# Neighbourhood attention: the bias is added on TensorE instead of VectorE

**Profile.** How to read it: one execution, slowest core, us unless ns; L and a number is a source line. 1 busy time by engine, 2 the same in 40 slices (tenths; PEclk the granted TensorE clock), 3 DMA queues, 4 the chain that set the end, 5 groups by cost and what they waited for, 6 DMA issues and landing times.

```text
span 2931.3 us, 44027 instructions
## 1 busy us (share of the span) xinstructions
PE 2828.8 (97%) x17694; PEld 2492.6 (85%) x17694; DVE 2013.9 (69%) x3397; ACT 1281.7 (44%) x2121; POOL 339.3 (12%) x380
## 2 busy tenths in 40 slices
PE   7999999998999999999999989999999999999998
PEld 6888898666888889888897889999979999887898
DVE  7789956555687656788655775666656689767764
ACT  4222244354422224222245565565455554645653
POOL 0000011322100001000011110022102210300100
PEclk8999999899999999999999999999999999999999
DMA  6666522011455534556432234455425579653453
GB/s 245 222 223 230 201 85 94 29 51 43 145 201 208 212 125 158 201 205 210 145 113 80 72 130 151 149 176 174 164 81 172 187 277 327 199 155 101 137 187 115
DMA packets 141194, 467.63 MB, mean 160 GB/s; under 512 B 27024, under 2 KB 29200, under 8 KB 140480
## 3 DMA queue, kind: packets, MB, share of 16 engines
q1 hardware_dynamic: 125440, 408.20, 41.2%
q0 software_dynamic: 15552, 56.63, 5.5%
HBM read 463.73 MB, written 1.05 MB: 159 GB/s over the span
## 4 chain that ended last, share of the span: by engine, by line
PE 80%; DVE 11%; ACT 5%; issue 2%; DMA 2%; POOL 1%; SPq 0%; ACTq 0%; DVEq 0%; POOLq 0%
PE bank L2657 24%; PE bank L2658 24%; PE bank L2659 24%; DVE sb_split_low L2061 3%; DVE sb_h_low L2148 1%; DMA sb_raw<-weights 1%; PE bank L2929 1%; PE bank L3100 1%; PE bank L2948 1%; DMA sb_ada_mlp<-ada 1%; DVE sb_temp L2075 1%; PE bank L2889 1%; DVE sb_x_res L2264 1%; DVE sb_temp L2142 1%; ACT sb_temp L1966 1%
## 5 line engine op out<-in xcount | busy, mean ns | idle before, releaser
L2657 PE MATMUL bank<-sb_h_high,sb_split_high 128*128 128x256 f32 (+1 forms) x3464 | 1116.6, 322 | 39.5 <-DVE sb_h_low L2156 16.5
L2658 PE MATMUL bank<-sb_h_low,sb_split_high 128*128 128x256 f32 (+1 forms) x3464 | 1097.8, 317 | 0.0
L2659 PE MATMUL bank<-sb_h_high,sb_split_low 128*128 128x256 f32 (+1 forms) x3464 | 1097.1, 317 | 0.0
L1646 ACT ACTIVATE sb_split_high<-sb_raw 128x1024 fp32r<-128x1024 f32 x620 | 646.4, 1051 | 306.6 <-PE bank L2659 286.2
L2061 DVE TENSOR_TENSOR sb_split_low<-sb_raw,sb_split_high 128x1024 fp32r<-128x1024 f32 x620 | 758.6, 1232 | 21.6 <-ACT sb_split_high L1646 21.5
L2657 PEld LDWEIGHTS bank<-sb_h_high,sb_split_high 128*128 128x128 f32 x3464 | 666.7, 192 | 100.9 <-issue 17.7
L2658 PEld LDWEIGHTS bank<-sb_h_low,sb_split_high 128*128 128x128 f32 x3464 | 667.8, 193 | 40.8
L2659 PEld LDWEIGHTS bank<-sb_h_high,sb_split_low 128*128 128x128 f32 x3464 | 667.0, 193 | 40.7
L2075 DVE CUSTOM_DVE_ANT_0 sb_temp<-sb_ada_ffn,sb_cond_ffn 128x1024 bf16<-128x1024 f32 x364 | 429.7, 1220 | 25.1 <-DMA sb_ada_ffn<-ada 16.0
L2657 PE MATMUL bank<-sb_hidden_high_ffn,sb_split_high 128*128 128x512 f32 (+1 forms) x830 | 280.4, 338 | 0.0
L2659 PE MATMUL bank<-sb_hidden_high_ffn,sb_split_low 128*128 128x512 f32 (+1 forms) x830 | 279.2, 336 | 0.0
(11 more groups left out here) (329 smaller groups left out, 3498.2 us busy)
## 6 DMA issues: line engine op xcount, KB each, us to landing
sb_raw<-weights SPq DMA_DIRECT2D x620, 512.0 KB, 3.4
sb_ada_ffn<-ada SPq DMA_DIRECT2D x114, 512.0 KB, 4.6
sb_ada_ffn<-ada POOLq DMA_DIRECT2D x90, 512.0 KB, 3.8
sb_ada_mlp<-ada POOLq DMA_DIRECT2D x18, 512.0 KB, 5.6
sb_ada_mlp<-ada SPq DMA_DIRECT2D x18, 512.0 KB, 5.9
sb_cond_ffn<-cond SPq DMA_DIRECT2D x3, 1024.0 KB, 5.4
sb_na_raw<-na_rpb SPq DMA_DIRECT2D x32, 96.0 KB, 6.8
sb_x_res<-tokens SPq DMA_DIRECT2D x4, 512.0 KB, 7.7
```

The costliest lines, as they stand in the source:

```text
L1646: do.activation(m.high[s % HIGHS][:, :], m.raw[s % RAWS][:, :], identity).then_inc(*act.mark("split_high", s))
L2657: do.matmul(out, ah, bh, start=start and j == 0, stop=False)
L2658: do.matmul(out, ah, bl, start=False, stop=False)
L2659: last = do.matmul(out, al, bh, start=False, stop=stop and j == len(terms) - 1)
```

**Timings so far.**

| what | before |
|---|---|
| median of 3 runs | 2935.95 us (2933.18 to 2937.01) |
| the profiled execution's own time / its span | 2933.31 us / 2931.3 us |
| TensorE products busy, whole span | 2828.8 us (97%) |
| VectorE busy, whole span | 2013.9 us (69%) |
| attention stretch, 2600 to 2702 us: TensorE / VectorE / ScalarE busy | 94.38 / 80.71 / 56.13 us of 102 |
| granted TensorE clock in that stretch | 0.98 |

**Computes.**

```python
def row_step(args):                       # one row of 64 queries
    ...
    bias = jnp.take(rpb_cols, dr, axis=1)...                  # [heads, 64, 4 * 64]
    s_lat = jnp.einsum('bqhd,bkhd->bhqk', q_row, k_strip) * scale + bias
    s_lat = jnp.where(mask, s_lat, -jnp.inf)
    s_ctx = jnp.einsum('bqhd,bkhd->bhqk', q_row, kc) * scale
    p = jax.nn.softmax(jnp.concatenate([s_ctx, s_lat], -1), axis=-1)
    return jnp.einsum('bhqk,bkhd->bqhd', p, jnp.concatenate([vc, v_strip], 1))
```

**Patch.** VectorE no longer adds the bias. TensorE leaves the accumulation of the latent half of each bank open, and then multiplies the identity with the slice of the bias tile into the same half: one more float32 product of 128 x 128 with 128 x 256 for each head and unit, 32 in all. It waits for the bias tile before it; VectorE's maximum now waits for that product.

```diff
--- before.py
+++ after.py
@@ -1151,7 +1151,7 @@
     "weigh_copy", "ml_masked", "ml_weighted", "ml_den", "even_mean", "even_root", "even_rstd",
     "even_scaled", "even_normed", "swish", "decay_act", "decay_dve", "decay_pool", "factor_act", "factor_dve",
     "factor_pool", "keys_copy", "inner_masked", "state_dve", "gla_copy", "gla_scaled", "gla_normed", "mla_scaled",
-    "uq_out", "uk_out", "weights", "na_bias", "na_biased",
+    "uq_out", "uk_out", "weights", "na_bias",
 )
 
 
@@ -2546,7 +2546,7 @@
     def pair_max(kind, u, n):
         col = m.cols[u % 6]
         for c in range(2):
-            dve.wait_ge("na_biased" if kind == "na" else "scored", (kind, u, c))
+            dve.wait_ge("scored", (kind, u, c))
             do.tensor_reduce(col[:, c:c + 1], m.bank[(2 * u + c) % 3][:, 0:n], AX.X, ALU.max, negate=True).then_inc(
                 *dve.mark("maxed", (kind, u, c)))
 
@@ -2564,17 +2564,10 @@
             raw, bias = [t[:, :].rearrange("p (m n) -> p m n", n=GRID_W) for t in (m.na_raw[hd % 4], m.na_bias[hd % 4])]
             dve.wait_ge(f"rpb{hd % 4}", (hd, 1))
             if pair >= 2:
-                dve.wait_ge("na_biased", ("na", 2 * pair - 3, c))
+                dve.wait_ge("scored", ("na", 2 * pair - 3, c))
             do.tensor_tensor(bias, raw[:, ::-1, ::-1], mask, ALU.add).then_inc(*dve.mark("na_bias", hd))
 
     def na_scores(u):
-        at = (2 - 2 * (u % 2)) * GRID_W
-        for c in range(2):
-            hd, bank = 2 * (u // 2) + c, m.bank[(2 * u + c) % 3]
-            dve.wait_ge("na_bias", hd)
-            dve.wait_ge("scored", ("na", u, c))
-            do.tensor_tensor(bank[:, LAT], bank[:, LAT], m.na_bias[hd % 4][:, at:at + NX_TOK], ALU.add).then_inc(
-                *dve.mark("na_biased", ("na", u, c)))
         pair_max("na", u, T)
 
     def pair_normalise(kind, u, n):
@@ -3122,16 +3115,20 @@
         wait_for_tile(pe, "na_q", tile)
         wait_for_tile(pe, "cna_k", tile)
         wait_for_tile(pe, "na_k", tile)
+        at = (2 - 2 * qt) * GRID_W
         for c in range(2):
             free((2 * u + c) % 3)
         for part in range(2):
             for c in range(2):
                 bank, rows = (2 * u + c) % 3, slice(HD * c, HD * c + HD)
-                last = do.matmul(m.bank[bank][:, COLS[part]], m.na_q[rows, tile, qt * P:(qt + 1) * P], m.na_k[part][rows, NA_K + tile, :],
-                                 start=True, stop=True)
-                if part:
-                    last.then_inc(*pe.mark("scored", ("na", u, c)))
-                    read[bank] = "exped", ("na", u, c)
+                do.matmul(m.bank[bank][:, COLS[part]], m.na_q[rows, tile, qt * P:(qt + 1) * P], m.na_k[part][rows, NA_K + tile, :],
+                          start=True, stop=part == 0)
+        for c in range(2):
+            hd, bank = 2 * tile + c, (2 * u + c) % 3
+            pe.wait_ge("na_bias", hd)
+            do.matmul(m.bank[bank][:, LAT], m.C("ident"), m.na_bias[hd % 4][:, at:at + NX_TOK], start=False, stop=True).then_inc(
+                *pe.mark("scored", ("na", u, c)))
+            read[bank] = "exped", ("na", u, c)
 
     work = {"warm": warm, "sum": sum_of_squares, "rstd_spread": rstd_spread, "first_square": first_square, "ada_block": ada_block, "mean_sum": mean_sum, "near_sum": near_sum, "near_sums": near_sums, "small_sum": small_sum, "up": up, "down": down, "fm": fm,
             "out": out, "tm": tm, "forget": forget, "rope": rope, "da_scores": da_scores, "da_turn": da_turn,
```

**Outcome.** Run time stayed within half a per cent, up by 0.28%.

The changed kernel took 2943.53 us (median of 8 runs, 2941.03 to 2946.39), against 2936.48 us before (8 runs, 2933.18 to 2939.29): a ratio of 1.0028, 95% interval 1.0018 to 1.0038, so about 7 us slower.

The account below looks back on a forecast made before the run. The prediction took TensorE to be nearly as full as VectorE and to become the limit in the early turns. It summed 14.4 us of products less 9.4 us of payback to +5 us, so 2941 us, range 2931 to 2949 us.

Parts of the forecast that it names:

- Size of the work: On TensorE: 32 plain float32 identity products of 256 columns at 0.45 us each, 14.4 us more work, nothing running beside them.
- Payback by waits that vanish: On TensorE: all 7.4 us of recorded waits gone and about 2 us of small gaps, 9.4 us together.
- the 2 us: On TensorE: small gaps hidden under modelled ends, such as 0.5 us ahead of the sums in a turn of 7.41 us.
- What pays: In the loop: VectorE, 13.6 us lighter, should no longer keep TensorE waiting, which pays for the identity products.
- the relief: On VectorE: 32 bias adds of 426 ns dropped, 13.6 us; about 0.7 us less per turn where VectorE sets the pace.
- Where the turns grow: Early turns, full projection pieces: TensorE becomes the limit and turns grow; last turns, half pieces: VectorE's relief roughly pays.
- The way to a clear loss: Chain of scores, maximum, exponential: the identity adds latency, waits stay, the whole 14.4 us stands, 2950 us; no separate chance given.

**Why the predicted time held, and half of its reason did not.**

**The main cause.** The change puts 32 plain float32 products of 0.48 us, 15.5 us, on TensorE, which was already nearly full in the attention loop, and so makes TensorE the engine that sets the loop's length. The 15 turns of the loop, from the first unit's exponential to the last one's, went from 88.9 to 93.0 us, and the kernel from 2936.5 to 2943.5 us (ratio 1.0028, 1.0018 to 1.0038). Shortening only these products, by rounding bias and identity to the 32-bit format fp32r, brought the loop to 83.8 us and the kernel to 2931.6 us (0.9981, 0.9972 to 0.9990).

**Size of the work: nearly right.** The prediction took 0.45 us for a product from the nearest float32 products of 256 columns, 14.4 us in all; start to start it was 0.48 us, 15.5 us.

**Payback by waits that vanish: right in size, one term by luck.** It counted 7.4 us of TensorE's recorded waits as gone and 2 us more under modelled ends, 9.4 us. The waits are indeed 0.0 in the trace after; in 15 turns about 14.6 us of new work cost 4.1 us, so about 10.4 us were absorbed. But the 2 us had no row behind them: the 0.5 us given as their example, ahead of the weighted sums, stand in the trace as a recorded wait of 0.51 us and are already part of the 7.4 us. What the record shows in their place is a stretch of the loop before at the lower TensorE clock, behind the longest wait: there three pieces of work took 3.34 us that take 1.92 us a turn later, 1.4 us more, and after the change TensorE had no such stretch in the loop. The remaining 1.5 us or so are not located.

**What pays: wrong.** The prediction said that VectorE, lighter by 13.6 us, pays for the products. With VectorE's adds kept and the 32 products put on TensorE besides, the 15 turns took 93.0 us, just as without the adds, and the kernel 2941.7 us (1.0013, 1.0004 to 1.0022), not the 2952 us that the relief would demand. The relief was worth something only while TensorE was not the limit: with no bias added on either engine the turns took 80.1 us and the kernel 2927.6 us. The four combinations of the same 15 turns show it:

| TensorE's product | VectorE's add | 15 turns, us |
|---|---|---|
| no | no | 80.1 |
| no | yes (before) | 88.9 |
| yes | no (after) | 93.0 |
| yes | yes | 93.0 |

The add alone costs 8.7 us and the product alone 12.9 us; together they cost 12.9 us. This loop is as long as the longer of two lanes, it is not their sum. The change replaced a burden of 8.7 us by one of 12.9 us; the difference of 4.1 us is what the loop lost.

The relief itself was also counted too large. The 13.6 us are recorded lengths; two adds and the start of the maximum behind them lie 0.67 us apart (timeline of VectorE, before), so 32 adds hold VectorE for 10.7 us:

```profile
2610.23 0.76 DVE L2576 TENSOR_TENSOR bank<-bank,sb_na_bias 128x256 f32<-128x256 f32 x2
2610.90 1.28 DVE L2550 TENSOR_REDUCE sb_cols<-bank 128x1 f32<-128x512 f32 x2
```

**Where the turns grow: roughly right.** Early turns with full projection pieces should grow and the last, with half pieces, break even. The first five turns went from 29.3 to 30.5 us, the middle five from 32.4 to 34.9 us and the last five from 27.2 to 27.6 us. So the middle turns grew most, not the early ones. That the last break even is not the relief's doing either: with the adds kept they took 27.5 us.

**The way to a clear loss: out.** The prediction's strongest way to a clear loss was that the identity product adds its latency to the chain of scores, maximum and exponential, so that the waits stay and the kernel takes 2950 us. With the products taken off that chain, written where nothing reads them, the 15 turns took 93.0 us again and the kernel 2941.8 us (1.0019, 1.0010 to 1.0028): their length counts, not their place on the chain.

**How close the time came: in part luck.** The forecast was 5 us more and the kernel took 7 us more. Work and payback were each taken about 1 us too small, which cancels, and the loop alone lost 4.1 us. The prediction gave its largest chance, 0.49, to a change within 0.2%; the measured 0.28% lies in the class slower by over 0.2%, to which it gave 0.42.

Of the 7 us, 4.1 us are located in these turns. The rest is not assigned to a place: single executions differ by several microseconds in stages that the change does not touch, and the interval of the ratio reaches from 5 to 11 us. In the four other kernels the 15 turns account for the whole difference from the kernel before within 1 us: 8.7 of 9.6 us gained without any bias, 5.1 of 5.6 us gained with the rounded products, and 4.1 of 4.6 and 4.2 of 4.5 us lost with the products off the chain and with both additions.

**What to carry to other kernels.**

Before work is moved from one engine to another, price it on each: here the same addition took 0.33 us on VectorE (two in 0.67 us from start to start) and 0.48 us on TensorE, on a TensorE that could absorb some 10 us of 15 us of work. In a loop of two engines that wait for each other, as this one, cost the two lanes apart and compare the longer ones: here relief of the shorter lane earned nothing (93.0 us with and without VectorE's adds), and TensorE's gaps were filled all the same. When TensorE was to add the bias, the format of the operands decided: in the rounded format, which rounds the bias, the same change was faster than before by 0.1 to 0.3%, in plain float32 it was slower by 0.2 to 0.4%.

**What the runs showed of the hardware.**

A plain float32 product of 128 x 128 with 128 x 256 is recorded as two instructions and took 0.48 us from start to start; in the rounded format it is one record, and two of them with the switch behind them took 0.35 us, 0.18 us each, while such products in a row follow each other every 0.12 us (here two of a projection, kernel with the rounded products):

```profile
2612.15 0.28 PE L2654 MATMUL bank<-sb_h_high,sb_split_high 128*128 128x256 f32 x1
2612.27 0.28 PE L2655 MATMUL bank<-sb_h_low,sb_split_high 128*128 128x256 f32 x1
```

The Trainium skill, "FP8 and Floating Point Precision", section "TensorE Precision Notes", states that true float32 goes through the array in four passes; the trace agrees, with 0.48 against 0.12 us.

A wait of TensorE was followed here by a loss beyond its length. In the kernel before it waited 2.34 us for the copy of na_q, and of the scores that followed the first half took 1.01 us, which takes 0.54 us one turn later (timeline, TensorE's lines, before):

```profile
2638.32 0.51 PE L2657 MATMUL bank<-sb_split_high,sb_h_high 128*128 128x512 f32 x1 [2.34 <-DVE sb_na_q L2276]
...
2640.05 1.22 PE L3130 MATMUL bank<-sb_na_k_ctx,sb_na_q 64*128 64x256 f32 x4
2641.06 1.06 PE L3130 MATMUL bank<-sb_na_k_lat,sb_na_q 64*128 64x256 f32 x4
2642.05 1.58 PE L2889 MATMUL bank<-sb_const,sb_temp 128*128 128x128 f32 x8
2643.39 0.47 PE L2657 MATMUL bank<-sb_split_high,sb_h_high 128*128 128x512 f32 x1
...
2646.31 0.70 PE L3130 MATMUL bank<-sb_na_k_ctx,sb_na_q 64*128 64x256 f32 x4
2646.85 0.60 PE L3130 MATMUL bank<-sb_na_k_lat,sb_na_q 64*128 64x256 f32 x4
2647.38 1.08 PE L2913 MATMUL bank<-sb_na_wt,sb_na_v_ctx 128*64 128x256 f32 x8
...
2649.26 1.10 PE L2889 MATMUL bank<-sb_const,sb_temp 128*128 128x128 f32 x8
...
2650.11 0.47 PE L2657 MATMUL bank<-sb_split_high,sb_h_high 128*128 128x512 f32 x1
```

Both halves of the scores and the turning of the weights took 3.34 us (2640.05 to 2643.39) against 1.07 + 0.85 = 1.92 us a turn later. The granted clock from 2640 to 2660 us was 0.92; 1.01 against 0.54 us is about the ratio of its two levels, 1.2 and 2.4 GHz. This is one fall behind one wait; in the five other kernels TensorE waited at most 0.8 us at a time in the 15 turns, and the clock column shows 1.00 there. By that column the loop ran at 0.98 of full speed before and at 1.00 after, where TensorE never waited. The rows by stretch (length, then busy us and instructions of TensorE's products, its weight loads, VectorE, ScalarE, GpSimd, then granted clock, DMA share, GB/s), before:

```profile
1560.00:1600.00 40.00, 37.48 (x200) 29.28 (x199) 17.36 (x31) 16.52 (x32) 4.07 (x5) 1.00 0.20 66
...
2640.00:2660.00 20.00, 20.00 (x119) 14.58 (x120) 14.76 (x31) 10.39 (x22) 0.00 (x0) 0.92 0.50 131
...
2600.00:2700.00 100.00, 92.38 (x688) 75.15 (x688) 79.39 (x163) 55.52 (x120) 0.00 (x0) 0.98 0.43 105
```

After:

```profile
1560.00:1600.00 40.00, 37.48 (x186) 29.46 (x185) 17.36 (x31) 14.94 (x27) 4.07 (x5) 0.91 0.16 53
...
2605.00:2705.00 100.00, 100.00 (x705) 79.88 (x705) 65.93 (x123) 52.59 (x113) 0.00 (x0) 1.00 0.42 105
```

The first row of each, from 1560 to 1600 us, is a stage far ahead of the change: its clock was 1.00 in one profiled execution and 0.91 in the other, and 186 products fell into it instead of 200. How much of the 5.3 us by which the loop began later comes from such falls is not shown: in the kernel without any bias the clock was 0.91 there too, and its loop began 0.4 us later than before.

The last rows show how little of the headroom the busy share tells: 92.4 of 100 us before, yet 10.4 us of new work were absorbed in 89 us of turns. The Trainium skill, "Perfetto Trace Analysis", section "Identifying the Most-Contended Engine", holds TensorE's matmul busy share to be no good measure of how close one is to the roofline, because pipelined instructions look smaller in the trace. These rows agree that it is a poor measure, but not with the reason: here the records look longer than the work, 0.28 us for products that follow each other every 0.12 us.
